# A mixture of 32 experts: experts visited by their row counts, and a table of places spread by identity products on TensorE

**Profiler page.** One profiled execution on the slowest core, in us unless ns is written; L12 is line 12 of the kernel. 1 busy time (PEld: TensorE's weight loads), 2 busy tenths in 40 slices (PEclk: granted clock), 3 DMA queues, 4 the chain that ended last, 5 costly groups with the idle time before them and its releaser, 6 DMA issues.

```text
span 1501.0 us, 36345 instructions
## 1 busy us (share of the span) xinstructions
PE 1389.4 (93%) x14349; PEld 1060.5 (71%) x14350; DVE 629.7 (42%) x1436; ACT 391.9 (26%) x814; POOL 331.4 (22%) x658
## 2 busy tenths in 40 slices
PE   7989999989999999999999769999866999999678
PEld 7979999879899989999888535555423555555323
DVE  3556766456464645465437851111100111111018
ACT  4123444344444544411122141111000011111004
POOL 0000000000000000000144345555422455555211
PEclk9999999999999999999999879999978999999899
DMA  6420001051111111355222779976899997789987
GB/s 226 96 54 29 29 29 29 15 203 55 43 54 58 57 54 58 107 189 185 75 84 74 263 288 420 390 299 266 329 427 425 423 376 302 323 353 422 426 329 299
DMA packets 61649, 306.45 MB, mean 204 GB/s; under 512 B 9376, under 2 KB 16160, under 8 KB 34912
## 3 DMA queue, kind: packets, MB, share of 16 engines
q1 hardware_dynamic: 52592, 280.68, 47.9%
q0 software_dynamic: 8016, 21.90, 4.0%
q10 hardware_dynamic: 960, 2.75, 0.8%
HBM read 269.87 MB, written 32.67 MB: 202 GB/s over the span
## 4 chain that ended last, share of the span: by engine, by line
PE 81%; DMA 7%; DVE 5%; SPq 3%; issue 2%; ACT 1%; POOL 0%; ACTq 0%; DVEq 0%
PE ps L1140 18%; PE ps L1151 9%; DMA we<-w_moe 6%; PE ps L918 5%; PE ps L649 5%; PE ps L650 5%; PE ps L651 5%; PE ps L919 4%; PE ps L920 4%; SPq L565 3%; PE ps L847 2%; PE ps L811 2%; PE ps L970 2%; PE ps L971 2%; PE ps L972 2%; PE ps L829 2%
## 5 line engine op out<-in xcount | busy, mean ns | idle before, releaser
L1140 PE MATMUL ps<-we,xb 128*32 128x256 f32 x5312 | 343.2, 400 | 62.7 <-DMA we<-w_moe 55.5
L1140 PEld LDWEIGHTS ps<-we,xb 128*32 128x32 f32 x5312 | 167.6, 114 | 198.0 <-issue 69.0
L2091 DVE COPY hb<-ps 128x128 f32<-128x128 f32 x83 | 24.2, 292 | 381.8 <-PE ps L1119 381.8
L1151 PE MATMUL ps<-we,hb 128*32 128x256 f32 x2656 | 161.0, 383 | 0.4 <-DVE hb L2091 0.4
L649 PE MATMUL ps<-xT_hi,win_hi 128*128 128x358 f32 (+1 forms) x432 | 145.4, 337 | 8.1 <-DVE win_lo L1590 8.1
L650 PE MATMUL ps<-xT_lo,win_hi 128*128 128x358 f32 (+1 forms) x432 | 142.4, 330 | 0.0
L651 PE MATMUL ps<-xT_hi,win_lo 128*128 128x358 f32 (+1 forms) x432 | 142.2, 329 | 0.0
L918 PE MATMUL ps<-xT_hi,wgate_hi 128*128 128x352 f32 x384 | 133.4, 348 | 5.0 <-DVE wgate_lo L1755 3.1
L1151 PEld LDWEIGHTS ps<-we,hb 128*32 128x32 f32 x2656 | 87.1, 112 | 60.4 <-issue 4.3
L919 PE MATMUL ps<-xT_lo,wgate_hi 128*128 128x352 f32 x384 | 124.5, 324 | 0.0
L920 PE MATMUL ps<-xT_hi,wgate_lo 128*128 128x352 f32 x384 | 124.4, 324 | 0.0
(11 more groups left out here) (371 smaller groups left out, 2456.7 us busy)
## 6 DMA issues: line engine op xcount, KB each, us to landing
we<-w_moe SPq DMA_DIRECT2D x192, 1024.0 KB, 21.2
win_raw<-w_u SPq DMA_DIRECT2D x18, 512.0 KB, 3.6
gates<-sgt SPq DMA_DIRECT2D x48, 176.0 KB, 1.8
back<-gates SPq DMA_DIRECT2D x8, 1056.0 KB, 6.3
wgate_raw<-w_mix SPq DMA_DIRECT2D x16, 512.0 KB, 3.8
yg<-y_rows SPq DMA_DIRECT2D x8, 1024.0 KB, 8.9
xT_raw<-xT SPq DMA_DIRECT2D x8, 536.0 KB, 8.2
kvb<-U SPq DMA_DIRECT2D x1, 4224.0 KB, 16.6
```

Of the source, the lines that this page charges most:

```text
L1140: last = pe.matmul(ps[rows_at(c), GU, 0:2 * QF], xb[:, k % XCH, rows_at(k // XCH)], w[:, :, QF * (c % 2):QF * (c % 2) + QF], start=k == 0, ...
L1151: last = pe.matmul(ps[rows_at(c), YBK, 0:DP], hb[:, k % HCH, rows_at(k // HCH)], we[slot][2][:, D * k + DP * c:D * k + DP * c + DP], start ...
```

**Timings so far.**

- time, median of 3 runs: 1504.33 us (1504.06 to 1504.67)
- profiled execution, its own time: 1502.85 us
- span of the profile: 1501.0 us
- TensorE matmul busy: 1389.4 us (93%)
- VectorE, ScalarE, GpSimd busy: 629.7, 391.9, 331.4 us
- HBM traffic: 269.87 MB read, 32.67 MB written
- chain that ended last, by engine: PE 81%, DMA 7%, DVE 5%, SP queue 3%
- chain that ended last, weights of the experts: DMA we<-w_moe 6%

**Task.**

```python
def hier_moe(h, lp):                       # h: 1056 live rows x 1024
    g_sel = argmax(h @ w_rg + b_rg)        # 1 of 4 groups
    e_logits = (h @ w_re + b_re).reshape(n_tok, 4, 8)
    top_v, top_i = top_k(e_logits[rows_t, g_sel], 2)
    gate = (softmax(top_v) * g_prob).reshape(-1)
    expert = (g_sel[:, None] * 8 + top_i).reshape(-1)
    ...
    # every expert e, on the rows that chose it; weights (1024x512, 1024x512, 512x1024) float32
    y = (silu(x @ w_gate[e]) * (x @ w_up[e])) @ w_down[e]
    return segment_sum(y * gate, token)    # then LN(alpha * h + f)
```

**Patch.** The experts are renumbered at run time. Experts 0 and 1 keep the first two seats. A comparison of every expert's row count with all others (ties broken by number) gives its rank; seats then go alternately to the least and the greatest count left, so that the middle counts sit last. One product spreads counts and expert numbers by seat over all partitions; SyncE reads the number of the expert in a seat (`perm_i`) before it issues its transfers, and `blk_i` is built with jumps between the columns of successive experts. The table `tokens` is no longer spread by 16 operations on 32 partitions: sixteen products with 32 columns of the identity put the table (`rank_f`) into four banks of PSUM, and two operations of ScalarE and two of VectorE, on 128 partitions each, write `tokens` from there. `dest` is spread as before.

```diff
# TensorE
+            pe.matmul(ps[0:NE, 2, 0:2], seen[3][:], ones_r[:, 0:2], start=True, stop=True, skip_group_check=True
+                      ).then_inc(s("r_count"), 1)
             fill_tokens(12, 18)
+            pe.wait_ge(s("listed"), 1)
+            for c in range(PARTS):
+                for o in range(PARTS):
+                    last = pe.matmul(ps[BT * o:BT * o + BT, TOKEN_BANKS[c], 0:NCOL], ident[:, BT * c:BT * c + BT], rank_f[:],
+                                     start=True, stop=True, skip_group_check=True)
+                last.then_inc(s("listed"), 1)
+            pe.wait_ge(s("seats"), 1)
+            pe.matmul(ps[:, 3, 0:2 * NE], ones[0:NE, :], seated[:].rearrange("p k i -> p (k i)"), start=True, stop=True
+                      ).then_inc(s("seats"), 1)
             pe.wait_ge(s("blk_done"), 1)
# ScalarE
-            spread(act_part, tokens, rank_i, 0, float(PARTS), ACT_SHARE).then_inc(s("tokens"), 1)
+            for c in (0, 2):
+                act.wait_ge(s("listed"), c + 2)
+                last = act.activation(quarter(tokens[:], c), ps[:, TOKEN_BANKS[c], 0:NCOL], ACT.Identity, bias=part_c[:],
+                                      scale=float(PARTS))
+            last.then_inc(s("tokens"), 1)
# VectorE, once, ahead: bonus, bonus_c (rank bonus of experts 0 and 1, ties), part_c, seat, twos
...
+            dve.tensor_copy(rank_f[:], rank_i[:]).then_inc(s("listed"), 1)
-            spread(dve_part, tokens, rank_i, 0, float(PARTS), DVE_SHARE).then_inc(s("tokens"), 1)
             dve.wait_ge(s("r_count"), 1)
-            link(dve.tensor_scalar(cnt_i[:], ps[:, 0, 0:NE], float(BT - 1), None, ALU.add))
+            link(dve.scalar_tensor_tensor(out=key[:], in0=ps[:, 0, 0:NE], scalar=float(NE), in1=bonus[:], op0=ALU.mult,
+                                          op1=ALU.add))
+            link(dve.tensor_copy(cnt_c[0:NE, :], ps[0:NE, 2, 0:1]))
+            link(dve.scalar_tensor_tensor(out=key_c[0:NE, :], in0=cnt_c[0:NE, :], scalar=float(NE), in1=bonus_c[0:NE, :],
+                                          op0=ALU.mult, op1=ALU.add))
+            link(dve.scalar_tensor_tensor(out=seated[:, 0, :], in0=key[0:NE, :], scalar=key_c[0:NE, :], in1=twos[0:NE, :],
+                                          op0=ALU.is_gt, op1=ALU.mult, accum_out=rank2[0:NE, :]))
+            link(dve.tensor_scalar(spot[0:NE, :], rank2[0:NE, :], -(NE + 0.5), None, ALU.add))
+            link(dve.scalar_tensor_tensor(out=spot[0:NE, :], in0=spot[0:NE, :], scalar=-1.0, in1=spot[0:NE, :], op0=ALU.mult,
+                                          op1=ALU.max))
+            for k, x in enumerate((cnt_c, const[:, K_TOK:K_TOK + 1])):
+                last = dve.tensor_scalar(seated[:, k, :], seat[0:NE, :], spot[0:NE, :], x[0:NE, :], ALU.is_equal, ALU.mult)
+            last.then_inc(s("seats"), 1)
+            for c in (1, 3):
+                dve.wait_ge(s("listed"), c + 2)
+                last = dve.tensor_scalar(quarter(tokens[:], c), ps[:, TOKEN_BANKS[c], 0:NCOL], float(PARTS), part_c[:], ALU.mult,
+                                         ALU.add)
+            last.then_inc(s("tokens"), 1)
+            dve.wait_ge(s("seats"), 2)
+            dve.tensor_copy(perm_i[:], ps[0:1, 3, NE:2 * NE]).then_inc(s("plan"), 1)
+            link(dve.tensor_copy(by_seat[:, 0:NE], ps[:, 3, NE:2 * NE]))
+            link(dve.tensor_tensor(jump[:], by_seat[:, 1:NE + 1], by_seat[:, 0:NE], ALU.subtract))
+            link(dve.tensor_scalar(cnt_i[:], ps[:, 3, 0:NE], float(BT - 1), None, ALU.add))
...
-            link(dve.tensor_reduce(blk[:, 0:1], reach[:], AX.X, ALU.add))
-            link(dve.tensor_tensor(reach[:], reach[:], nblk[:], ALU.mult))
-            link(dve.tensor_reduce(blk[:, 1:2], reach[:], AX.X, ALU.add))
+            link(dve.scalar_tensor_tensor(out=jump[:], in0=reach[:], scalar=1.0, in1=jump[:], op0=ALU.mult, op1=ALU.mult,
+                                          accum_out=blk[:, 0:1]))
+            link(dve.scalar_tensor_tensor(out=reach[:], in0=reach[:], scalar=1.0, in1=nblk[:], op0=ALU.mult, op1=ALU.mult,
+                                          accum_out=blk[:, 1:2]))
# SyncE
             def load_expert(e, slot):
+                own = expert_at(e)                       # perm_i[e]
                 done = sp.value_load(last_blk[0:1, bass.ds(e - WSLOTS, 1)], min_val=0, max_val=NBLK - 2) + 1
                 sp.wait_ge(s("gu_mm"), done)
-                load_stage(e, slot, 0)
-                load_stage(e, slot, 1)
+                load_stage(own, slot, 0)
+                load_stage(own, slot, 1)
                 sp.wait_ge(s("y_mm"), done)
-                load_stage(e, slot, 2)
+                load_stage(own, slot, 2)
...
-            sp.wait_ge(s("listed"), 4)
+            sp.wait_ge(s("plan"), 3)
+            sp.wait_ge(s("listed"), 8)
+            third_e = expert_at(2)
             for stage in range(3):
-                load_stage(2, 2, stage)
-            sp.wait_ge(s("plan"), 2)
+                load_stage(third_e, 2, stage)
```

More of the change, by code:

```diff
@@ L203 @@
 DVE_SHARE, ACT_SHARE = (0, 1), (2, 3)
+TOKEN_BANKS = (4, 5, 6, 1)
 LEAD, AHEAD_X = 6, 3
@@ L412, in build @@
         first_i = r.take("first_i", [P, 2], I32)
+        bonus = r.take("bonus", [P, NE])
+        seat = r.take("seat", [P, NE])
+        twos = r.take("twos", [P, NE])
+        bonus_c, part_c = (r.take(n, [P, 1]) for n in ("bonus_c", "part_c"))
+        perm_i = r.take("perm_i", [1, NE], I32)
         idx = r.take("idx", [P, 2 * XR], I32)
@@ L426, in build @@
         hb = r.take("hb", [P, HCH, P])
+        key = r.take("key", [P, NE])
+        seated = r.take("seated", [NE, 2, NE])
+        jump = r.take("jump", [P, NE])
+        by_seat = r.take("by_seat", [P, NE + 1])
+        key_c, cnt_c, rank2, spot = (r.take(n, [P, 1]) for n in ("key_c", "cnt_c", "rank2", "spot"))
         assert r.at <= moe_small - NTL * D * 4
@@ L434, in build @@
         pad = nc.alloc_sbuf_tensor_at("pad", [P, NCOL], F32, offset=moe_small)
+        rank_f = nc.alloc_sbuf_tensor_at("rank_f", [P, NCOL], F32, offset=moe_small + third + 2048)
         rank_i = nc.alloc_sbuf_tensor_at("rank_i", [P, NCOL], I32, offset=moe_small + third)
@@ L473, in spread, with quarter @@
                 for o in range(PARTS):
-                    last = put(table[BT * o:BT * o + BT].rearrange("p e (n c) -> p c (e n)", c=PARTS)[:, c, :],
-                               of[BT * c:BT * c + BT, :], scale, float(o + add))
-            return last
+                    last = put(quarter(table[BT * o:BT * o + BT], c), of[BT * c:BT * c + BT, :], scale, float(o + add))
+            return last
+        def quarter(table, c):
+            return table.rearrange("p e (n c) -> p c (e n)", c=PARTS)[:, c, :]
         @block.sync
@@ L565, in load_stage, with expert_at @@
                     sp.dma_start(we[slot][n][:, c], src).then_inc(s(f"we_in{slot}{stage}"), 16)
+            def expert_at(e):
+                return sp.value_load(perm_i[0:1, bass.ds(e, 1)], min_val=0, max_val=NE - 1)
             def load_expert(e, slot):
+                own = expert_at(e)
                 done = sp.value_load(last_blk[0:1, bass.ds(e - WSLOTS, 1)], min_val=0, max_val=NBLK - 2) + 1
                 sp.wait_ge(s("gu_mm"), done)
-                load_stage(e, slot, 0)
-                load_stage(e, slot, 1)
+                load_stage(own, slot, 0)
+                load_stage(own, slot, 1)
                 sp.wait_ge(s("y_mm"), done)
-                load_stage(e, slot, 2)
+                load_stage(own, slot, 2)
             def put_rows(t):
@@ L1094, in _ @@
             route_places(2)
-            pe.matmul(ps[:, 0, 0:NE], ones_r[:], seen[3][:], start=True, stop=True).then_inc(s("r_count"), 1)
+            pe.matmul(ps[:, 0, 0:NE], ones_r[:], seen[3][:], start=True, stop=True, skip_group_check=True)
+            pe.matmul(ps[0:NE, 2, 0:2], seen[3][:], ones_r[:, 0:2], start=True, stop=True, skip_group_check=True
+                      ).then_inc(s("r_count"), 1)
             fill_tokens(12, 18)
+            pe.wait_ge(s("listed"), 1)
[7 more added lines that the diff above has]
+                      ).then_inc(s("seats"), 1)
             pe.wait_ge(s("blk_done"), 1)
@@ L1172, in _ @@
             gate_up(0, 0, 1, True)
-            pe.wait_ge(s("plan"), 2)
+            pe.wait_ge(s("plan"), 3)
             more_blocks(0, 0, 0, 1)
@@ L1524, in _ @@
             act.activation(tick[:, 2:3], zero[0:1, :], ACT.Copy).then_inc(s("y_read"), 1)
-            act.wait_ge(s("listed"), 1)
-            spread(act_part, tokens, rank_i, 0, float(PARTS), ACT_SHARE).then_inc(s("tokens"), 1)
-            act.wait_ge(s("listed"), 2)
+            for c in (0, 2):
[3 more added lines that the diff above has]
+            last.then_inc(s("tokens"), 1)
+            act.wait_ge(s("listed"), 6)
             spread(act_part, dest, pad, -PARTS, 1.0, ACT_SHARE).then_inc(s("listed"), 1)
             silu(0)
-            act.wait_ge(s("plan"), 2)
```

(25 more changed lines are left out.)

**Forecast.** TensorE (about 490 us) and DMA (514 us) limit the experts' stage in turns. DMA's 514 us plus 15 to 20 us gives about 532 us, 45 us less than before; predicted 1460 us, range 1444 to 1480.

**Effect.** Faster: a run takes 2.7% less time than it did.

The changed kernel took 1464.62 us (median of 4, 1461.97 to 1466.46) against 1504.50 us for the kernel before: a ratio of 0.9732, 95% interval 0.9714 to 0.9751, some 40 us faster. The forecast was 1460 us, within 1444 to 1480 us. The profiled execution took 1463.21 us, its span is 1461.4 us, 39.6 us shorter than that of before.

What follows compares the result with a forecast made beforehand.

Steps and rivals of the forecast that it cites:

- Two limits that take turns: Experts' stage, 876 to 1453 us: TensorE needs about 490 us, transfers 514 us; it takes 577 us because neither is busy throughout.
- 45 us forecast: Experts' stage: alternating small and large experts brings it to about 532 us, 45 us less than before.
- 15 to 20 us above the DMA time: Experts' stage: estimated excess over 514 us of DMA, first pairs limited by TensorE, later ones a little by DMA.
- its 490 us of work: Experts' stage: TensorE's need for all 83 blocks at about 5.9 us each, from two stretches where it never waits.
- Later pairs limited by DMA: Experts' stage: pairs of 5 to 7 blocks take TensorE 30 to 41 us against 32 us of DMA; later ones slightly DMA-limited.
- The part on TensorE that spreads the table: Before the first block: VectorE loses 4.06 us of spreading but gets other work; no gain, at most 2 us of loss.
- 101.6 us of waits for weights: Experts' stage of the kernel before: sum given for TensorE's waits for weights.

**Why the prediction was right.**

The main cause, with its proof: the order in which the experts are visited. With every expert put back into the seat of its own number, and all other parts of the change kept, the kernel took 1504.8 us against 1502.6 us for the kernel before (ratio 1.0008, interval 0.9997 to 1.002), where the change itself has a ratio of 0.9732.

- **Two limits that take turns.** The prediction read from the kernel before that TensorE needed some 490 us for its 83 blocks and DMA some 514 us, and that the stage took 577 us because large experts came together (DMA at 0.78 from 939 to 1079 us) and then small ones (TensorE busy for 56 of 88 us). It holds. In the kernel after, DMA stands at 0.98 and TensorE is busy for 375 of 384 us from 900 to 1284 us. Falling counts, which put all large experts first and all one-block experts last, took 1541.5 us in one run, with DMA at 0.70 over 288 us and then at 426 GB/s while TensorE starved.

- **The size: 45 us forecast, 40 us measured.** The forecast stage was 532 us, the measured one 536.6 us. The forecast put 15 to 20 us above the DMA time, for early pairs in which TensorE would be the limit and later ones in which DMA would be. Of DMA's time 24 x 0.38 = 9 us go unused before 900 us, where the third expert's load waits for the table of destinations (its first transfer is issued at 886.1 us; the kernel before lost 7 us there, at a share of 0.70), 384 x 0.02 = 8 us from 900 to 1284 us, and 130 x 0.05 = 6.5 us after it, mostly behind the last load: 23 us. Only the 8 us in the middle are what the forecast described; the two ends it had not sized. That its sum still came within 5 us of the stage is in part luck.

- **Where the 40.6 us of the stage came from.** The stage of the experts went from 577.2 to 536.6 us. TensorE's waits for weights fell by 55.5 - 25.0 = 30.5 us. The same products took 504.2 - 490.9 = 13.3 us less. Fewer of them ran in starved stretches, where the granted clock was 0.77 (88 us) and 0.87 (64 us) of 2.4 GHz on average, a mixture of the levels 2.4 and 1.2 GHz: in the 88 us TensorE was busy for 55.7 us with 641 products, 87 ns each, and in the 140 us before them, at a clock of 1.00, for 138.0 us with 2347, 59 ns each. That the clock alone makes this difference was not run. Short waits at the change from one expert to the next rose by 4.9 us. That makes 38.9 us. The second part was no term of the forecast, which took its 490 us of work from stretches at full clock. The Trainium skill, "TensorE: Matmul & The Clock Gate", section "HAM oscillation — how this bites in real kernels", says that a kernel whose products stop for DMA between pieces keeps falling back to the slow clock; the traces agree, with 0.77 in the starved 88 us of the kernel before and 1.00 from 900 to 1284 us in the kernel after.

- **Later pairs limited by DMA.** The forecast took pairs of least and greatest to hold some 5 to 7 blocks, and the later ones to be limited by DMA "a little". By the counts of this input one pair holds 8 blocks, seven hold 6 and one 5, but the last six only 3 or 4, about 18 to 24 us of TensorE at 5.9 us a block against the forecast's 32 us of DMA. In the kernel after all 25.0 us of the waits for weights lie behind 1284 us, where experts of one to three blocks remain (118 us at a DMA share of 1.01, 424 GB/s). With a sixth of the bytes left out of most loads, the time fell to 1440.7 us in one run, the waits to 7.0 us, and the granted clock of the end rose from 0.89 to 0.98; but from 900 to 1284 us TensorE did the same work with DMA at 0.87, and no product waited for weights there in either kernel. So TensorE is the limit for the first three quarters of the stage, with DMA close behind at 0.98, and the transfers for the last quarter.

- **The rate of the transfers.** The trace has 424 to 426 GB/s in the stretches of 88 to 144 us in which DMA is full. The Trainium skill, "DMA: Bandwidth & Descriptors", section "Where 436 GB/s comes from", has the HBM side bind loads at about 358 GB/s for each core, half of what one HBM stack gives to two cores; this case, with one core at work, shows 426 GB/s, so that figure does not bind here and the measurement decides.

- **The part on TensorE that spreads the table.** Forecast: no gain and at most 2 us of loss ahead of the first block. Measured: the first block starts at 877.1 instead of 876.1 us, and 9.8 instead of 8.3 us after the table is ready, although VectorE no longer spends 4.06 us on the spread; the ranking, two evictions and the second product took its place. With the old spread put back under the new order the kernel took 1467.7 us (ratio 0.9771, interval 0.9755 to 0.9788, against 0.9732 for the change), so the products earn a few us, which the ranking spends: with the order of before the whole of the new machinery came out even.

- **A number that was misread.** The forecast quoted 101.6 us of waits for weights. It counts the matmuls and the weight loads that run beside them; the matmuls alone waited 55.5 us. The sum did not use it, but no gain of 100 us was ever there.

- **The counting is more than this input needs.** A fixed order, two experts from each group of eight in turn, took 1453.6 us (ratio 0.9679, interval 0.9663 to 0.9696): 11 us less than the change by the medians, 8 us by the ratios. Its last weights land at 1400.1 us instead of 1404.5 us, with DMA at 1.00 instead of 0.98 from 900 to 1284 us. Behind them it has 2.1 us of products left, the changed kernel 9.2 us, since its last seat holds an expert of two blocks and that of the fixed order one of one block. What the fixed order would do with other row counts was not run.

What stays open is what TensorE waits for in the short waits at the change of expert, which rose from 4.2 to 9.1 us. Of the 9.1 us, 8.0 lie in eleven waits of 0.5 to 1.2 us, each ahead of the block that follows an expert of one block. The kernel before has four such waits (3.1 us), since most of its one-block experts come in a row, where the next one waits for its weights anyway. With the new machinery and the order of before the short waits were 4.4 us, so they belong to the order; nothing was run on their cause.

**What to carry to other kernels.**

Where weights stream through a few slots and the work on them is uneven, compare busy time and DMA share stretch by stretch: if each is the limit in its own stretch, the order is worth up to the difference between the stage and the longer of the two sums (577 - 514 = 63 us here, of which 40 us came with the change and 49 us with the fixed order). Mixing large and small within the window of the slots matters, not the ranking: ranked without alternating, the same experts cost 39 us. The last load should be one that leaves little work behind it (2.1 against 9.2 us here). When the transfers bind at the end, DMA time lost at the start is worth a look; here it was 9 us, and no run tried to get it back.

**What the runs showed of the hardware.**

On ScalarE an operation on 32 partitions cost nearly as much as one on 128: 6.94 / 8 = 0.87 us on 32 x 297 elements from SBUF and 0.92 us on 128 x 297 from PSUM. On VectorE it was 4.06 / 8 = 0.51 us and 0.88 to 0.90 us, so one operation on 128 partitions cost less than two on 32 and did the work of four; how much of the difference comes from reading PSUM and float32 instead of SBUF and int32 was not run. The sixteen products that make this possible took 4.09 us of TensorE in a stretch where it had little else to do.
